# The feed-forward loop's entry, and the accumulators of the second pair of up products

### What is the reference?

```python
D_MODEL, SEQ, D_FF, FFN_CONV_WIDTH = 1024, 1024, 2816, 3
...
h2 = rms_norm(x, norm2_g[l])
up = h2 @ w_up[l].astype(h2.dtype)              # 1024 x 5632
up = causal_depthwise_conv(up, ffn_dw_w[l])     # three taps along the sequence
gate, val = jnp.split(up, 2, axis=-1)
x = x + (jax.nn.silu(gate) * val) @ w_down[l].astype(up.dtype)
```

### Which lines change?

In `ffn_first`, the gate and value of the second tile go to TBB and OBB (`FF_OUT`) in place of PB[0] and PB[1], without the waits for those buffers; ScalarE and VectorE read them there. TensorE enters the loop without waiting for all engines: it waits for the last read of PB in `ffn_first` (`cv0_0`) alone. The warm-up matmuls (`warm(pe, TBB, 5)`) at the end of `ffn_first` are left out. A down step's wait goes from the low part `lo2_1` to the last sum `y3_7` of the iteration before; in the first iteration that is the end of VectorE's work in `ffn_first`. ScalarE and VectorE enter the loop as before.

```diff
--- before.py
+++ after.py
@@ -1594,6 +1594,10 @@
 
         FF_OUT = [TBB, OBB]
 
+        def up_bank(b, j, i):
+
+            return FF_OUT[b] if i is None and j else PB[b]
+
         def ffn_units(steps):
 
             at_u, offs = 0, []
@@ -1621,7 +1625,10 @@
             return prior
 
         def ffn_pe(pe, ph, steps, u0, n=None):
-            pe.start(ph, "norm2" if ph == "ffn_first" else None)
+            pe.start(ph, {"ffn_first": "norm2", "ffn_loop": "ffn_first", "ffn_last": None}[ph])
+            if ph == "ffn_loop":
+                pe.tiles_of = None
+                pe.e.wait_ge(dve_done, done_in("dve", "ffn_first", "cv0_0"))
             prior, offs = ffn_banks(steps), ffn_units(steps)
 
             def free(b, s, j, i):
@@ -1639,10 +1646,12 @@
                             if i is None and j == 0:
                                 dense_unit(pe, PB, slot, HH, HL, ((None, f"g{s}_{j}"), (None, f"v{s}_{j}")))
                                 continue
-                            free(0, s, j, i)
-                            dense(pe, PB[0], slot, 0, HH, HL, f"g{s}_{j}")
-                            free(1, s, j, i)
-                            dense(pe, PB[1], slot, 1, HH, HL, f"v{s}_{j}")
+                            if i is not None:
+                                free(0, s, j, i)
+                            dense(pe, up_bank(0, j, i), slot, 0, HH, HL, f"g{s}_{j}")
+                            if i is not None:
+                                free(1, s, j, i)
+                            dense(pe, up_bank(1, j, i), slot, 1, HH, HL, f"v{s}_{j}")
                     else:
                         slot = unit(pe, u0 + offs[s], i, 6)
 
@@ -1650,7 +1659,7 @@
                         if s == 3:
                             pe.e.wait_ge(dve_done, at_mark(pe, "dve", "lo0_1", i))
                         elif i is not None:
-                            pe.e.wait_ge(dve_done, at_last(pe, "dve", "lo2_1", i))
+                            pe.e.wait_ge(dve_done, at_last(pe, "dve", f"y3_{KT - 1}", i))
                         for m in range(KT):
                             free(2 + m % 2, s, m // 2, i)
                             dense(pe, FF_OUT[m % 2], slot, m, UH[half], UL[half], f"d{s}_{m}", nk=2,
@@ -1658,8 +1667,6 @@
 
             if n is None:
                 body(None)
-                if steps[0][0] == "up":
-                    warm(pe, TBB, 5)
             else:
                 pe.iters = n
                 with pe.e.Fori(0, n) as i:
@@ -1699,11 +1706,11 @@
                         act.e.wait_ge(pe_done, at_mark(act, "pe", f"g{s}_{j}", i))
 
                         e.activation(carry[:, 4 * (s // 2) + 2 * j + 0:4 * (s // 2) + 2 * j + 0 + 1], epsc[:, 0:1], ACT.Copy)
-                        e.activation(G[:, j, :], PB[0][:, :], ACT.Copy, scale=tap(tile, 2, i)).then_inc(act_done, act.mark(f"ag{s}_{j}"))
+                        e.activation(G[:, j, :], up_bank(0, j, i)[:, :], ACT.Copy, scale=tap(tile, 2, i)).then_inc(act_done, act.mark(f"ag{s}_{j}"))
                         act.e.wait_ge(pe_done, at_mark(act, "pe", f"v{s}_{j}", i))
 
                         e.activation(carry[:, 4 * (s // 2) + 2 * j + 1:4 * (s // 2) + 2 * j + 1 + 1], epsc[:, 0:1], ACT.Copy)
-                        e.activation(V[:, j, :], PB[1][:, :], ACT.Copy,
+                        e.activation(V[:, j, :], up_bank(1, j, i)[:, :], ACT.Copy,
                                               scale=tap(FF_TILES + tile, 2, i)).then_inc(act_done, act.mark(f"av{s}_{j}"))
                         act.e.wait_ge(dve_done, at_mark(act, "dve", f"cg{s}_{j}", i))
                         e.activation(G[:, j, :], G[:, j, :], ACT.Silu).then_inc(act_done, act.mark(f"si{s}_{j}"))
@@ -1777,7 +1784,7 @@
                             dve.e.wait_ge(act_done, at_mark(dve, "act", f"a{x}{s}_{j}", i))
                             for t, name in ((1, f"c1{x}{s}_{j}"), (0, f"c{x}{s}_{j}")):
                                 d = 2 - t
-                                e.scalar_tensor_tensor(buf[:, j, d:], PB[b][:, 0:S - d],
+                                e.scalar_tensor_tensor(buf[:, j, d:], up_bank(b, j, i)[:, 0:S - d],
                                                                 tap(tile, t, i), buf[:, j, d:],
                                                                 ALU.mult, ALU.add).then_inc(dve_done, dve.mark(name))
                                 if t:
```

### What does the profiler show before the change?

One profiled execution on the slowest core, in us unless ns is written; L12 is line 12 of the kernel. 1 busy time (PEld: TensorE's weight loads), 2 busy tenths in 40 slices (PEclk: granted clock), 3 DMA queues, 4 the chain that ended last, 5 costly groups with the idle time before them and its releaser, 6 DMA issues.

```text
span 2896.5 us, 35617 instructions
## 1 busy us (share of the span) xinstructions
PE 2765.9 (95%) x13524; PEld 2208.4 (76%) x13524; DVE 1602.5 (55%) x1975; ACT 684.9 (24%) x1246; POOL 324.1 (11%) x310
## 2 busy tenths in 40 slices
PE   8989988999999999999999999999999999999996
PEld 6756656778888888877888888888766777777774
DVE  7755553545455445565544454445466666666654
ACT  2233341221111111122011011011033433434431
POOL 0699800000000000021000000000000000000000
PEclk9999999999999999999999999999999999999998
DMA  4211112234343443424222222222233222222131
GB/s 168 87 59 59 58 58 93 84 129 147 136 165 132 146 158 116 159 102 160 73 74 85 87 72 72 87 87 69 77 144 118 73 79 80 72 75 73 55 123 67
DMA packets 48634, 286.61 MB, mean 99 GB/s; under 512 B 6592, under 2 KB 6720, under 8 KB 18624
## 3 DMA queue, kind: packets, MB, share of 16 engines
q1 hardware_dynamic: 21776, 118.50, 11.7%
q0 software_dynamic: 14544, 105.91, 10.7%
q10 hardware_dynamic: 12256, 61.39, 5.5%
HBM read 248.03 MB, written 29.36 MB: 96 GB/s over the span
## 4 chain that ended last, share of the span: by engine, by line
PE 83%; DVE 10%; ACT 3%; issue 2%; DMA 1%; SPq 0%; DVEq 0%; ACTq 0%
PE PB L241 12%; PE PB L242 12%; PE PB L243 11%; PE OBB L241 10%; PE OBB L243 9%; PE OBB L242 9%; PE TBB L778 4%; PE TBB L241 2%; PE TBB L243 2%; PE TBB L242 2%; PE PB L827 2%; PE OBB L892 2%; PE PB L833 1%; PE OBB L887 1%; DVE on L2069 1%
## 5 line engine op out<-in xcount | busy, mean ns | idle before, releaser
L241 PE MATMUL PB<-HH,WH 128*128 128x512 f32 x1488 | 587.8, 395 | 24.8 <-DVE A L555 8.9
L242 PE MATMUL PB<-HL,WH 128*128 128x512 f32 x1488 | 582.8, 392 | 0.0
L243 PE MATMUL PB<-HH,WL 128*128 128x512 f32 x1488 | 582.5, 391 | 0.0
L241 PE MATMUL OBB<-HH,WH 128*128 128x512 f32 x1024 | 418.5, 409 | 21.7 <-ACT vF L1014 7.5
L242 PE MATMUL OBB<-HL,WH 128*128 128x512 f32 x1024 | 402.5, 393 | 0.0
L243 PE MATMUL OBB<-HH,WL 128*128 128x512 f32 x1024 | 402.1, 393 | 0.0
L241 PEld LDWEIGHTS PB<-HH,WH 128*128 128x128 f32 x1488 | 281.8, 189 | 91.0 <-issue 27.3
L242 PEld LDWEIGHTS PB<-HL,WH 128*128 128x128 f32 x1488 | 281.9, 189 | 59.9 <-issue 1.9
L243 PEld LDWEIGHTS PB<-HH,WL 128*128 128x128 f32 x1488 | 281.5, 189 | 59.6
L257 DVE TENSOR_TENSOR WL<-RAW,WH 128x2048 fp32r<-128x2048 f32 x101 | 235.5, 2332 | 64.1 <-DMA WH<-units 31.0
L2309 POOL DMA_DIRECT2D WH<-units x85 | 45.8, 538 | 1896.6 <-PE PB L241 1135.1
(11 more groups left out here) (347 smaller groups left out, 4019.2 us busy)
## 6 DMA issues: line engine op xcount, KB each, us to landing
RAW<-units SPq DMA_DIRECT2D x85, 1024.0 KB, 4.7
WH<-units POOLq DMA_DIRECT2D x85, 1024.0 KB, 5.1
gs<-units ACTq DMA_DIRECT2D x16, 1024.0 KB, 4.8
gu<-gs ACTq DMA_DIRECT2D x16, 1024.0 KB, 3.9
RAW<-gu SPq DMA_DIRECT2D x16, 1024.0 KB, 4.9
WH<-gu POOLq DMA_DIRECT2D x16, 1024.0 KB, 5.6
tmpd<-xr SPq DMA_DIRECT2D x112, 64.0 KB, 2.0
A<-xT SPq DMA_DIRECT2D x4, 1024.0 KB, 9.6
```

The lines of the kernel that those rows point to most:

```text
L241: first = pe.e.matmul(out, wh, xh, start=start, stop=False)
L242: pe.e.matmul(out, wh, xl, start=False, stop=False)
L243: return pe.e.matmul(out, wl, xh, start=False, stop=stop), first
```

### How long did it take before?

| what | value |
|---|---|
| median of three runs | 2901.13 us |
| lowest run | 2898.91 us |
| the profiled execution, its own time | 2898.21 us |
| its span in the trace | 2896.5 us |
| TensorE matmul (PE) busy | 2765.9 us, 95% |
| VectorE (DVE) busy | 1602.5 us, 55% |
| ScalarE (ACT) busy | 684.9 us, 24% |
| share of PE in the chain that ended last | 83% |
| mean granted TensorE clock | 0.987 |

### Faster or slower?

Faster: a run takes 0.63% less time than it did.

The kernel takes 2882.1 us in the median of four runs (2879.83 to 2883.99), against 2900.57 us in the median of three runs of the kernel before on the same occasion: a ratio of 0.9937, 95% interval 0.9919 to 0.9954, so between 13.3 and 23.5 us less. A fourth run of the kernel before took 7917 us and is left out of both; with it the median is 2900.85 us. The profiled execution took 2881.39 us, and its span is 2879.7 us where it was 2896.5 us.

What follows compares the result with a forecast made beforehand. The matrix engine was taken as the limit, stopped only twice before the feed-forward loop. 4.1 us before the second pair plus 10.8 us at the border make 14.9 us; 2901.1 - 14.9 gives 2886 us, range 2879 to 2893.

Steps and rivals of the forecast that it cites:

- 14.9 us of stops that go away: Before the feed-forward loop: 4.1 us before the second pair plus 10.8 us at the border, all on the path.
- The first stop: Before the second pair: the wait for PB (2.67 us) and half clock after it (1.4 us) go, about 4.1 us.
- the second at 10.8 us: At the loop's border: 8.15 us of warm-up and idle plus 2.7 us at half clock go, about 10.8 us.
- Both lay on the path in full: Feed-forward part: everything lies on the path, as the matrix engine never waits for the others in the loop; 14.9 us.
- The claim that the reads of PB and the third weight unit's split: Loop's first pair: PB free since about 588, split begun at 599.85 taking 2.28 us, early enough for arrival at about 602.6.
- ScalarE and VectorE did cross the border unnoticed: Loop's entry: both still cross the border, with some 8 us left to do, during a pair lasting 22 us.
- The new buffers moved nothing into the down products: Later down products: they see their sums in TBB and OBB long after the second pair is read, so nothing moves.
- The 1.4 and 2.7 us at half clock: After the two stops: seven matmuls before the loop lose 1.4 us, 13 after the border lose 2.7 us.
- The way to the other side: Loop's entry: split or entry late after all, engine idle 8 us without warm-up and longer at half clock, about 2904 us.

### Why was the prediction right?

The forecast was 2886 us with a range of 2879 to 2893, from 14.9 us of stops that go away; measured were 2882.1 us. The stops behaved as forecast and gave 15.3 us. The medians fell by some 3 us more than that, which the forecast does not explain; its range was wide enough to hold them.

**The main cause: TensorE, the limit of the feed-forward part, no longer stops twice before the loop.** Before, it waited 2.67 us for PB in front of the second pair, and 8.15 us at the loop's border (4.45 us of warm-up matmuls and 3.71 us idle), and after each it ran some matmuls at 1.2 GHz. From the first up product to the second block's first product the part took 741.23 us before and 725.96 us after, and 725.94 us in a second trace of the change. Each stop was taken away alone: with the new buffers only, 735.73 us; with the border only left out, 731.81 us. The lengths of the part in five kernels then add up from waits and from losses at half clock, each read from its own trace. The measure is the distance from one matmul's start to the next one's, usually 0.2267 us (the second pair's 96 matmuls after the change, from 578.65 to 600.41 us). In the kernel before, the last matmul ahead of the wait is

```profile
580.48 0.39 PE L243 MATMUL PB<-HH,WL 128*128 128x512 f32 x1
```

and the next began at 583.53 us, so the wait counts as 3.05 - 0.23 = 2.82 us, in the same way for each kernel; the loss at half clock is the excess of the following distances over 0.2267 us:

| kernel | wait before the pair | half clock after it | border | half clock after it | sum | part less 725.96 |
|---|---|---|---|---|---|---|
| before | 2.82 | 1.42 | 8.15 | 2.73 | 15.1 | 15.3 |
| before, no warm-up | 2.82 | 1.45 | 8.15 | 2.74 | 15.2 | 15.2 |
| before, longer warm-up | 2.83 | 1.51 | 8.17 | 0.10 | 12.6 | 12.6 |
| border left out only | 2.83 | 2.94 | 0 | 0 | 5.8 | 5.9 |
| new buffers only | 0 | 0 | 8.15 | 1.56 | 9.7 | 9.8 |

With the longer warm-up the clock at the loop's start was 1.00; its 0.10 us is the first distance alone, 0.33 us.

**The steps that held.** The first stop was put at 4.1 us and was 2.82 + 1.42 = 4.24 us in the kernel before; the second at 10.8 us and was 8.15 + 2.73 = 10.9 us. Both lay on the path in full: the part's gain in the traces, 15.3 us, is their sum, to 0.2 us. That it comes out so closely owes something to the comparison: the forecast's terms and the 741.23 us are read from one and the same trace. (TensorE's other waits in the part, 2.9 us for VectorE's sums in `ffn_last`, are the same before and after.) The claim that the reads of PB and the third weight unit's split, VectorE's making of its low part, come in time was right (586.12 and 595.77 us, for a loop that began at 600.41). For the split the forecast left half a microsecond, as it took the split's old end, 602.1 us, and an arrival at 602.6. The trace has 4.6 us, since VectorE makes the split behind its reads of the second tile's gate, which came earlier too. ScalarE and VectorE did cross the border unnoticed behind the loop's first pair. The new buffers moved nothing into the down products either: TBB's and OBB's second-pair sums were read by about 604.5 us, and the first down product wrote TBB at 643.9.

**Terms that are not constants.** The 1.4 and 2.7 us at half clock were taken from one trace and treated as properties of the stops. They are not: after the same 2.67 us of idle time the low clock held for 7 matmuls in the kernel before and for 14 with only the border left out, and after the same 3.71 us at the border for 13 before and for 7 with only the new buffers. So each half of the change alone measured 1.4 us off its term (5.5 for 4.1 expected, 9.4 for 10.8), in opposite directions, while both together remove every stretch at half clock and come out right. The Trainium skill, "TensorE: Matmul & The Clock Gate", Part 1 ("What's actually happening"), states such a spread for a kernel's start: the same kernel was seen with 6, 11 or 14 matmuls at the low clock. This case's traces show a like spread behind idle times within a kernel, with 7, 13 and 14.

**The way to the other side did not come about.** The forecast held against itself that without the warm-up matmuls a late entry would leave TensorE idle for 8 us and at half clock for longer, near 2904 us. The entry was not late. And with the border kept and the warm-up matmuls alone left out, TensorE did idle for 8.00 us, yet the loss at half clock was 2.74 us as against 2.73 us, and the part took 741.19 us (741.23 with them): in these two traces the longer idle time cost no more than the short one. As the loss varies by 1.2 us and more after equal idle times, a small difference stays possible.

**What stays open.** The medians fell by 18.5 us and, in a second comparison on another occasion, by 19.7 us (ratio 0.9939, interval 0.9926 to 0.9953), 3 to 4 us more than the part's 15.3 us, which both intervals hold too. With the new buffers alone and with the border alone left out they fell by 5.9 and 10.0 us, within 0.6 us of what the part lost. The traces show no gain behind the part: what follows it took 1596.45 us before and 1596.95 and 1597.05 us after. Ahead of it, the first up product began at 558.82 us before and at 556.79 and 554.11 us after; in four other kernels, with the same work up to there, it began anywhere from 555.04 to 560.22 us. The three traces with the new buffers are the earliest three of the seven. One of them, that of the new buffers alone, is from an execution 2.4 us faster than its kernel's median, so this can be the spread of single executions, but seven traces don't settle it. It is not shown either whether most executions of the kernel before lose more at half clock than its one trace. Where the 3 to 4 us come from, if they are real, stays open.

**On the buffers.** The matrix engine went on while others read its last result, as it summed elsewhere: from 578.65 us on TensorE wrote TBB without a gap while ScalarE and VectorE read PB until 586.12 us. The Trainium skill, "PSUM — Partial Sum Buffer", "Summary: rules for kernel authors", advises matmuls that run while PSUM is read to target a different bank; the trace agrees.

### What carries over to other kernels?

Where one engine is the limit of a long phase, look at its entries: a border that lets every engine finish can be narrowed, for the limiting engine alone, to the reads of the buffers that it overwrites first, and here that was worth 9.4 us by itself without any spare buffer. Ask of a buffer reuse in the prologue what else lies free at that time; two buffers that the loop first writes 43 us after its entry took away another 5.9 us (731.81 to 725.96 us). And count the matmuls behind an idle time that run at the low clock as part of its price, with a spread, since the same wait cost 1.4 us in one trace and 2.9 us in another.

### What did the runs show of the hardware that was not expected?

The granted clock fell to 0.50 during or soon after an idle time of only 2.67 us, in all four traces that have it, and the matmuls that followed ran at 1.2 GHz, 0.43 us apart where 0.23 us is usual, for 7 to 14 of them, that is 3.0 to 6.1 us. How many did not follow from the idle time: 2.67 us gave 7 and 14, 3.71 us gave 13 and 7, 8.00 us gave 13. An idle time of 1.86 us, ahead of the first up product, left the clock at 1.00. Warm-up matmuls that ended 3.71 us before the work came back kept nothing of the clock and cost nothing either (741.19 us without them, 741.23 with them), whereas warm-up matmuls that went on to within 0.28 us of it (18 in place of 10) kept the clock at 1.00 and were worth 2.6 us.
